# Layer 0's merge gates, six of eight parts of the first 256 latent tokens, made beside the mLSTM scans and kept in DRAM

**Profile.** The page is one execution under the profiler, slowest core; times in us unless marked ns, Lnnn a source line. Parts: engine busy times, 40 slices in busy tenths (PEclk is TensorE's granted clock), DMA queues, the critical chain, the costliest instruction groups (busy, mean ns, idle before and its releaser), DMA issues.

```text
span 5875.8 us, 64032 instructions
## 1 busy us (share of the span) xinstructions
PE 4020.7 (68%) x23448; PEld 2399.3 (41%) x23448; DVE 3199.4 (54%) x7529; ACT 700.2 (12%) x1475; POOL 2779.7 (47%) x2602
## 2 busy tenths in 40 slices
PE   7889776777998964554456677888897544334446
PEld 5677543335565842221124434456685400000001
DVE  5421688567624885756644404645378775664430
ACT  2310122114000001000000001233200100000000
POOL 0000143566432445777776761000024677777775
PEclk9999888879999986665567888899999755555556
DMA  7545575899987989999999994121469999999999
GB/s 274 199 169 164 180 247 182 284 326 324 318 289 264 357 325 340 385 372 397 362 405 406 405 400 167 39 56 49 136 231 368 339 390 392 403 363 402 409 405 374
DMA packets 628584, 1747.51 MB, mean 297 GB/s; under 512 B 84344, under 2 KB 182520, under 8 KB 626608
## 3 DMA queue, kind: packets, MB, share of 16 engines
q0 software_dynamic: 379904, 1384.47, 62.0%
q1 hardware_dynamic: 216880, 302.74, 15.5%
q10 hardware_dynamic: 31488, 56.23, 2.7%
HBM read 1711.16 MB, written 32.07 MB: 297 GB/s over the span
## 4 chain that ended last, share of the span: by engine, by line
DMA 17%; PE 13%; issue 12%; POOL 9%; DVE 8%; ACT 1%; POOLq 0%; ACTq 0%; DVEq 0%
DMA arena<-in_peer_v,arena 11%; POOL arena L3367 9%; DMA arena<-in_peer_u,arena 5%; PE bank L850 3%; PE bank L1381 2%; DVE arena L2438 2%; PE bank L1424 2%; PE bank L1303 1%; PE bank L861 1%; PE bank L1325 1%; DVE arena L1725 1%; PE bank L1353 1%; PE bank L1255 1%; PE bank L946 1%; DVE arena L2302 0%
## 5 line engine op out<-in xcount | busy, mean ns | idle before, releaser
L3367 POOL DMA_INDIRECT arena<-in_peer_u,arena x1280 | 1431.0, 1118 | 1981.8 <-DVE arena L2328 843.6
L2438 DVE CUSTOM_DVE_ANT_0 arena<-arena 128x1024 f32<-128x1024 f32 x1280 | 1541.1, 1222 | 990.6 <-DMA arena<-in_peer_u,arena 974.6
L1424 PE MATMUL bank<-arena 128*32 128x256 f32 x10240 | 1113.0, 532 | 1234.9 <-DMA arena<-in_peer_v,arena 1229.5
L3367 POOL DMA_INDIRECT arena<-in_peer_v,arena x1280 | 1324.2, 1035 | 702.0 <-PE bank L1424 340.3
L1424 PEld LDWEIGHTS bank<-arena 128*32 128x32 f32 x10240 | 252.1, 127 | 2042.2 <-DMA arena<-in_peer_v,arena 1900.4
L850 PE MATMUL bank<-arena 128*128 128x512 f32 (+1 forms) x1600 | 637.4, 551 | 38.0 <-DVE arena L1949 10.4
L1303 PE MATMUL bank<-arena 128*128 128x256 f32 x2560 | 624.9, 405 | 21.3 <-DVE arena L2277 12.3
L1303 PEld LDWEIGHTS bank<-arena 128*128 128x128 f32 x2560 | 513.9, 204 | 134.5 <-issue 49.9
L850 PEld LDWEIGHTS bank<-arena 128*128 128x128 f32 x1600 | 317.4, 205 | 305.8 <-issue 287.7
L1381 PE MATMUL bank<-arena 128*128 128x256 f32 x1280 | 295.9, 393 | 33.4 <-DVE arena L2199 21.2
L1325 PE MATMUL bank<-arena 128*128 128x256 f32 x1280 | 289.3, 383 | 11.3 <-ACT arena L3078 4.5
(11 more groups left out here) (278 smaller groups left out, 3772.1 us busy)
## 6 DMA issues: line engine op xcount, KB each, us to landing
arena<-in_w_in SPq DMA_DIRECT2D x152, 1024.0 KB, 9.5
arena<-in_mod_w POOLq DMA_DIRECT2D x20, 2048.0 KB, 12.0
arena<-in_peer_wq SPq DMA_DIRECT2D x40, 1024.0 KB, 6.4
arena<-in_w_branch SPq DMA_DIRECT2D x30, 1024.0 KB, 5.4
arena<-in_w_out SPq DMA_DIRECT2D x20, 1024.0 KB, 7.1
arena<-in_peer_u,arena POOLq DMA_INDIRECT x1280
arena<-in_peer_v,arena POOLq DMA_INDIRECT x1280
arena<-in_w_branch SPq DMA_DIRECT2D x20, 512.0 KB, 8.0
```

The lines of the kernel that those rows point to most:

```text
L1424: i = mm(banks[6 + g // 2][32 * j:32 * j + 32, (g % 2) * W:(g % 2 + 1) * W], G["ws"][:, g, 32 * m:32 * m + 32], G["row"][ROW_BUFFER["v", i ...
L2438: v.tensor_tensor_reduce(u, u, G["h2"][it % 2], 1.0, 0.0, ALU.mult, ALU.add, G["dots"][:, n:n + 1]).then_inc(*pr.step("dot", it, n))
L3367: fl.done(eng.indirect_dma_start(G["row"][x], None, table, bass.IndirectOffsetOnAxis(ids[:, n:n + 1], 0)), f"row_landed{x}", (kind + "_lan ...
```

**Old kernel.**

| what | value |
|---|---|
| median of 3 runs | 5880.32 us (5867.57 to 5884.21) |
| the profiled execution, its own time | 5877.57 us |
| span of the profile | 5875.8 us |
| granted TensorE clock, mean | 0.776 of full speed |
| TensorE busy | 4020.7 us (68%) |
| VectorE busy | 3199.4 us (54%) |
| ScalarE busy | 700.2 us (12%) |
| GpSimd busy | 2779.7 us (47%) |
| DMA | 1747.51 MB, mean 297 GB/s |

**Task.**

```python
def merge(ys, gates_pre, w_branch, w_out):
    gates = jnp.split(gates_pre, N_BRANCH, axis=-1)
    acc = jax.nn.sigmoid(gates[0]) * (ys[0] @ w_branch[0])
    for i in range(1, N_BRANCH):
        acc = acc + jax.nn.sigmoid(gates[i]) * (ys[i] @ w_branch[i])
    return acc @ w_out
# gates_pre is h @ w_in[:, gate columns]; h is the normed stream, known before any branch
...
def peer_ffn(h, wq, keys, u, v):          # per block of 128 tokens, 128 experts for each token
    ...
        u_sel = jnp.take(u, expert, axis=0)
        v_sel = jnp.take(v, expert, axis=0)
        act = jax.nn.gelu(jnp.einsum('nd,nhkd->nhk', xb, u_sel).astype(jnp.float32), approximate=False)
        return jnp.einsum('nhk,nhkd->nd', (gate * act).astype(dt), v_sel)
```

**Modification.** The gate products of the six parts of branches 1 to 3 of pass l0 (first 256 tokens) are made by a new generator `gates_made`, three parts woven into each of the two mLSTM scans, one unit of 16 matmuls to every second step of the scan. ScalarE takes tanh of each bank (two slots in YP, the tile that holds the peer call's sums later) and writes it to DRAM, now one array for each layer. During the late convolution ScalarE reads the rows back into the two gate slots, one part ahead; there a merge unit is now one branch product. The plan of weights follows, and VectorE's first use of YP waits for the last two stores.

```diff
+def early_gates(p, f):
+    if f or p.name not in ("l0", "l1"):
+        return []
+    return merge_order(p, f) if p.name == "l1" else merge_parts(p, f)[0]
...
+def gates_early(p, f, part):
+    return part in early_gates(p, f)
...
+        GATES_OUT = {"l0": rows4(YP, 2), "l1": rows4(MA[:, 5 * D:7 * D], 4)}
...
+                if late(p) and h == 0:                 # weights: after those of mLSTM half 0
+                    for j, i in early_gates(p, 0)[:3]:
+                        plan_gate(l, pn, 0, j, i)
+            if late(p):
+                for j, i in early_gates(p, 0)[3:]:
+                    plan_gate(l, pn, 0, j, i)
...
+            def gates_made(p, parts):                  # TensorE
...
+                    names = [("gate", pn, 0, j, i_, e) for e in range(2)]
+                    for q in range(2):
+                        b = bank(("gate", pn, 0, j, i_, "pair", q))
+                        for e in range(2):
+                            w = weight_wide(names[e])
+                            for m in range(2):
+                                for k in range(QK):
+                                    i = mm(b[:, m * W:(m + 1) * W], w[:, k, (2 * q + m) * P:(2 * q + m + 1) * P],
+                                           HTk(p)[:, e * QK + k, 0:W], start=(e == m == k == 0), stop=(e == m == 1 and k == QK - 1))
+                        i.then_inc(*mn.step("full", ("gate", pn, 0, j, i_, "pair", q)))
...
+                        yield 7.2
...
-                        yield from first(part, 3) if what == "merge" else first(ending, 1)
+                        yield from first(part, 1) if what == "merge" else first(ending, 1)
...
+                    else:                              # VectorE, before YP is first written
+                        for n in range(2):
+                            eng.wait_ge(*at("gates_kept", 0, 2 * len(early_gates(L0, 0)) - 1 - n))
...
-                yield from mls_scan(p, 0)              # TensorE, VectorE and ScalarE alike
-                yield from mls(p, 1)
-                yield from mls_scan(p, 1)
+                if late(p):
+                    yield from weave(mls_scan(p, 0), gates_made(p, early_gates(p, 0)[:3]), 0.5)
+                    yield from mls(p, 1)
+                    yield from weave(mls_scan(p, 1), gates_made(p, early_gates(p, 0)[3:]), 0.5)
...
+            def gates_made(p, parts):                  # ScalarE
+                pn, ring = p.name, GATES_OUT[p.name].shape[1]
+                for j, i_ in parts:
+                    a = merge_order(p, 0).index((j, i_))
...
+                    for q in range(2):
+                        n = 2 * a + q
+                        if n >= ring:
+                            eng.wait_ge(*at("gates_kept", p.l, n - ring))
+                        eng.wait_ge(*at("full", ("gate", pn, 0, j, i_, "pair", q)))
+                        b = bank_of(("gate", pn, 0, j, i_, "pair", q))
+                        act(GATES_OUT[pn][:, n % ring, :], b[:, :], ACT.Tanh, scale=0.5)\
+                            .then_inc(*mn.step("read", ("gate", pn, 0, j, i_, "pair", q)))
+                        eng.wait_ge(*mn.latest())
+                        dma(gated[p.l, a, q], GATES_OUT[pn][:, n % ring, :], f"gates_kept{n % ring}", ("gates_kept", p.l, n))
+                        yield 0
...
             def gates_back(p, a, q):
...
+                if a >= ahead:                         # ahead is 2 in l1, 1 in l0
+                    eng.wait_ge(*at("gs_free", p.name, 0, *order[a - ahead], q))
+                eng.wait_ge(*at("gates_kept", p.l, 2 * a + q))
+                dma(gate_slot(p, 0, *order[a], q), gated[p.l, a, q], f"gates_back{a % ahead * 2 + q}", ("gsig", p.name, 0, *order[a], q))
```

More of the change, by code:

```diff
@@ L218, in late @@
     return p.name == "l0"
-def gates_early(p, f):
-    return p.name == "l1" and f == 0
+def early_gates(p, f):
[4 more added lines that the diff above has]
+    return part in early_gates(p, f)
 def pass_stages(p):
@@ L228, in pass_stages @@
         s = ["norm", "conv", "ret0", "rets0", "rets1", "mlss0", "mlss1", "attn"]
-        s[1:1] = ["gates"] * gates_early(p, 0)
+        s[1:1] = ["gates"] * (p.name == "l1")
         return s + [f"{x}{f}" for f in range(len(halves_of(p))) for x in ("merge", "out", "query")]
@@ L308, in units @@
     return dict(ret=12 + nb + 4 * rotated, scan=2 * nb + 4, mls=13 + nb, rows=2 + ROWS_LATER + nb, attn_in=9 + nb + 5 * rotated,
-                attn_mix=4 * nb + 2, merge=12 if gates_early(p, 0) else 36)
+                attn_mix=4 * nb + 2, merge=12 if p.name == "l1" else 36)
 def query_units(p, f):
@@ L573, in build @@
         GS_RING = rows4(MA[:, 4 * BB * LAT + KD * W:4 * BB * LAT + KD * W + 2 * D], 4)
-        GATES_OUT = rows4(MA[:, 5 * D:7 * D], 4)
+        GATES_OUT = {"l0": rows4(YP, 2), "l1": rows4(MA[:, 5 * D:7 * D], 4)}
         def gate_slot(p, f, j, i_, q):
-            if not gates_early(p, f):
+            if p.name != "l1" or f:
                 return GS[:, q, :]
@@ L683, in build @@
             conv_cols = {"conv_g": C_CONV_G, "conv_a": C_CONV_A}
-            if gates_early(p, 0):
-                for j, i in merge_order(p, 0):
+            if pn == "l1":
+                for j, i in early_gates(p, 0):
                     plan_gate(l, pn, 0, j, i)
@@ L721, in build @@
                             (j, i), e = n
-                            (plan_gate if e == 0 else plan_branch)(l, pn, f, j, i)
+                            if e == 0:
+                                plan_branch(l, pn, f, j, i)
                     parts = parts[1:]
@@ L725, in build @@
                     for j, i in part:
-                        if not gates_early(p, f):
+                        if not gates_early(p, f, (j, i)):
                             plan_gate(l, pn, f, j, i)
@@ L955, in early @@
                 mn.stage(("gates", p.name))
-                for j, i_ in merge_order(p, 0):
-                    yield from gate_products(p, 0, j, i_)
+                yield from gates_made(p, early_gates(p, 0))
+            def gates_made(p, parts):
+                pn = p.name
+                for j, i_ in parts:
+                    if pn == "l1":
+                        yield from gate_products(p, 0, j, i_)
+                        continue
+                    names = [("gate", pn, 0, j, i_, e) for e in range(2)]
[8 more added lines that the diff above has]
+                        i.then_inc(*mn.step("full", ("gate", pn, 0, j, i_, "pair", q)))
+                        if q:
+                            used(names[0])
+                            used(names[1])
+                        yield 7.2
             def opening(p):
@@ L1316, in merge_part @@
                 for j, i_ in part:
-                    if not gates_early(p, f):
+                    if not gates_early(p, f, (j, i_)):
                         yield from gate_products(p, f, j, i_, ring)
@@ L1461, in normed @@
                 yield from alternate(rows(p), mls(p, 0))
-                yield from mls_scan(p, 0)
-                yield from mls(p, 1)
-                yield from mls_scan(p, 1)
+                if late(p):
[3 more added lines that the diff above has]
+                else:
+                    yield from mls_scan(p, 0)
+                    yield from mls(p, 1)
+                    yield from mls_scan(p, 1)
                 yield from attn(p)
@@ L1650, in early @@
                 mn.stage(("gates", p.name))
-                for _ in merge_order(p, 0):
-                    for _ in range(4):
+                yield from gates_made(p, early_gates(p, 0))
+            def gates_made(p, parts):
+                for _ in parts:
+                    for _ in range(4 if p.name == "l1" else 2):
                         yield 0
@@ L2172, in merge_part @@
                 for j, i_ in part:
-                    for _ in range(0 if gates_early(p, f) else 4):
+                    for _ in range(0 if gates_early(p, f, (j, i_)) else 4):
                         yield 0
@@ L2631, in early, with gates_made @@
                 mn.stage(("gates", p.name))
[L2632 to L2635, removed]
+                yield from gates_made(p, early_gates(p, 0))
+                for x in range(4):
+                    eng.wait_ge(*at("gates_kept", p.l, 2 * len(early_gates(p, 0)) - 1 - x))
+                eng.wait_ge(*mn.latest())
+                eng.sem_inc(*mn.step())
+            def gates_made(p, parts):
+                pn, ring = p.name, GATES_OUT[p.name].shape[1]
+                for j, i_ in parts:
+                    a = merge_order(p, 0).index((j, i_))
+                    if pn == "l1":
+                        yield 0
+                        yield 0
                     for q in range(2):
                         n = 2 * a + q
-                        if n >= 4:
-                            eng.wait_ge(*at("gates_kept", n - 4))
+                        if n >= ring:
+                            eng.wait_ge(*at("gates_kept", p.l, n - ring))
```

(28 more changed lines are left out.)

**Estimate beforehand.** TensorE was taken to bound the late convolution, gathered rows the second scan. Terms: -84 + 50 + 30 - 25 + 10 = -19 us, leaned to -27 us for overlapping waits, giving 5853 us, range 5803 to 5897 us.

**After the run.** Run time went up by 1.1%.

| kernel | median us | runs | ratio to before (95%) |
|---|---|---|---|
| before | 5882.26 | 4 | |
| changed | 5943.99 | 4 (5942.94 to 5947.48) | 1.0113 [1.0097, 1.0129] |

The account below looks back on a forecast made before the run.

Parts of the forecast that it names:

- the price of the scans: Layer 0's two mLSTM scans: taking up 42 us of gate products each costs 30 us in the first, 50 in the second.
- the 25 us that attention was to give back: Attention after the scans in layer 0's latent pass: fewer gathers beside it, so it gets 25 us shorter.
- the gain in the late convolution: Late convolution and first merge parts: bound by TensorE, so nearly all of 84 us (six parts of 14 us) comes off.
- about 18 steps: Second scan: some 18 more gather steps of 1 MB, with 6 MB of weights, are 65 us; some 15 us fit gaps.
- Half of the first scan's products: First scan: TensorE is idle about 21 of 50 us, so half of its 42 us of products could hide.
- The tanh rows: Tanh rows of the gate products, written and read back: cost 10 us.
- A further 8 us: Whole kernel: forecast moved from the terms' sum of -19 us to -27 us, since the waits overlap.
- The strongest way to the other side: Scans run at the gathers' pace, attention gives nothing back: 31 us slower, 5911 us; slower by over 0.3% has chance 0.18.
- its 105: Both scans in the strongest way to the other side: 60 and 45 us longer, at the pace of the gathers.

**Why the prediction was wrong.**

It forecast 5853 us, 27 us faster; measured were 5944 us, 62 us slower, outside its range. Two steps failed above all: the price of the scans (80 us in the sum, 119 measured) and the 25 us that attention was to give back (it took 3 us more). A third, the gain in the late convolution (84 us, 75 measured), had overlooked a wait.

Main cause: the change moved not only the matmuls but also the expert layer's gathers, which are handed out by the cost units of the main work. Seventy more gathers fell into the stretch of the two mLSTM scans, where TensorE then waited for their rows (6.2 to 23.9 us in the first scan, 31.5 to 41.3 us in the second), and they left the attention and the late convolution. With the cost units charged where they had been before, and every gate product left in its new place, the kernel took 5879 us instead of 5944, which is the time of the kernel before. These 65 us are the whole loss: the same gathers cost 68 us in the scans (41 us of TensorE's busy time, for 36 more weighted sums and at a lower clock, and 27 us idle), but back in their old place only 24 us in the late convolution, where they run beside a chain of VectorE's work that TensorE has to wait for anyway, and nothing in attention. That the change then gained nothing either is a second fact: the gate products with their loads and stores still made the scans 50 us longer, for 52 us off the late convolution.

Point by point:

- The late convolution was taken as bound by TensorE, so that nearly all of 84 us of gate products would come off. (Four groups of 3.72 us to a part and six parts are 89 us and not 84; 88 us were measured.) This missed a wait. TensorE was busy for 299 of 309 us there, and 88 us of gate products and 23 us of weighted sums went away, but the stretch fell by 75 us only, because TensorE then stood idle for 39.5 us ahead of the convolution's mean, until VectorE's taps were done. The stage was bound by TensorE only as long as it had the gate products; right beneath lay the convolution's chain of taps on VectorE (0.70 us each). With half of the taps left out the changed kernel was 41 us faster. VectorE was busy for 27.84 of 50 us in the stretch that the prediction cited; such a share says nothing of a chain that must end before one given matmul.
- The scans were to grow by 80 us, 30 for the first and 50 for the second. They grew by 54.9 and 63.8 us, 119 together; this term was mis-sized by 39 us. That gathers come along was foreseen, and so was their number in the second scan (about 18 steps), but as many came into the first one, which was priced at 30 us. The extra steps brought the second table's rows into it early (23 weighted sums of them stood there instead of 5). With the gathers kept where they had been, the same products made the scans only 50 us longer. The products themselves took 52 and 53 us of TensorE's time and not 42, as they ran in part at the lower clock.
- Half of the first scan's products were to hide in its idle time. Without the extra gathers it was more: they took 45 us of TensorE's time and made the scan 14 us longer.
- Attention was to give back 25 us, with fewer gathers beside it. It gave nothing: 122.5 us before, 125.5 us after, with 19 instead of 38 steps of the first table beside it (its projections took 65.0 and 69.9 us). So those gathers had not set its length; what does was not tested. This term alone was off by 28 us.
- The tanh rows, written to DRAM and read back, were to cost 10 us. The traffic grew by 6.3 MB; its time was not measured by itself. The gate weights mattered little: with 9 of their 12 MB left out the kernel was 12 us faster, and the scans only 3 us shorter.
- A further 8 us were taken off because the waits would overlap. No run shows such a gain.
- The strongest way to the other side was named, with scans that run at the pace of the gathers and attention giving nothing, at 31 us slower. It is close to what happened, and still 31 us short: the scans took 14 us more than its 105, the late convolution gave 9 us less because of the taps, and the rest is spread over stages that it left out.

The clock is not the cause: in the scans it rose (0.65 to 0.78 and 0.77), and in the late convolution, where TensorE had idle time, it fell from 0.98 to 0.91.

**What to carry to other kernels.**

Where side work is paced by the cost of main work, moving a piece of main work moves side work too: say where each of the two is to stand, and charge the cost there. Before work is taken out of a stage that one engine bounds, look for the next matmul that waits for another engine's chain and count what would still cover that chain; the stage gives back what is taken out less the wait that comes bare (here 109 us of TensorE's busy time out, 75 us back). Idle time of an engine is room only if the work that comes with it, here the gathers, finds room in the same stretch too.

**What the runs showed of the hardware.**

With three quarters of the gate products left out, the second scan took 153.7 instead of 155.2 us: TensorE's busy time fell by 18 us, its wait for gathered rows of the second table rose by 16 us, and the granted clock fell from 0.77 to 0.67 of full speed (full is 2.4 GHz, the lower level 1.2 GHz). So in this stretch, where TensorE waits for gathered rows, leaving work out gave almost no time back: it became wait, and what was left ran more slowly.

One matmul that waits at the head of TensorE's queue held up more than its own result. During the 39.5 us ahead of the convolution's mean no weighted sum ran, GpSimd waited 44.0 us for one, and the DMA's rate fell to 101 GB/s (1700 to 1750 us), from 288 GB/s in the 50 us before.
